# A two-layer encoder trunk on eight cores: three more weight buffers, the first norm's gains spread by matmul, spatial weights in long rows, v's layer norm on VectorE, and another TensorE order in the gating stage

## The chip, the cores and the metric

The kernel runs on the 8 NeuronCores of one Trainium2 chip. Cores 0 to 3 sit on one die, cores 4 to 7 on the other. Each core computes 128 rows of the output by itself and nothing is exchanged between cores. The metric is the device time in microseconds (us) of the slowest core. Engines are named as in the profile: PE is TensorE (PEld its weight loads), DVE is VectorE, ACT is ScalarE, POOL is GpSimd, SP is SyncE, whose queue issues every DMA of this kernel.

## What is computed

The reference, cut to what matters here. Sequence 1024, model width 1024, one layer with a gated MLP mixer and one with sliding-window attention, each followed by a SwiGLU feed-forward; every sub-layer sits between two RMS norms.

```python
def gmlp_mixer(hn, w_in, b_in, ln_g, ln_b, w_s, b_s, w_out):
    z = jax.nn.gelu(hn @ w_in + b_in)          # 1024 -> 4096
    u, v = jnp.split(z, 2, axis=-1)            # 2048 each
    v = layer_norm(v, ln_g, ln_b)              # mean and variance over 2048
    v = v.reshape(bsz, nb, 128, 8, 256)
    ws = jnp.where(gmlp_block_mask()[None], w_s, jnp.zeros_like(w_s))
    mixed = jnp.einsum('gij,bnjgd->bnigd', ws, v) + b_s.T[None, None, :, :, None]
    gated = u * mixed.reshape(bsz, seq, GMLP_HALF)
    return gated @ w_out                       # 2048 -> 1024

for layer in range(2):
    if layer == 1: k_band, v_band = shared_kv(h, kv_norm, w_kv, cos, sin)
    hn = rms_norm(h, norm_mix_pre[layer])
    mix = gmlp_mixer(hn, ...) if layer == 0 else swa_sink_mixer(hn, k_band, v_band, ...)
    h = h + rms_norm(mix, norm_mix_post[layer])
    ff = swiglu(rms_norm(h, norm_ffn_pre[layer]), f_w_gate_up[layer], f_w_down[layer])
    h = h + rms_norm(ff, norm_ffn_post[layer])
```

The layer norm of v needs statistics over all of v before any of it may be mixed along the sequence.

## The kernel before, in words

A core holds 128 own rows ("o") and, in layer 0, 64 halo rows ("h"), which its attention window needs. Every weight matrix is cut into 99 units of 128 x 2048 float32 (1 MiB). A unit is loaded by SP into one of four `raw` buffers. ACT copies it, rounded to fp32r, to `WH` (line L843, `hi(i)`, semaphore `w_hi`), DVE subtracts to get the rest, `WL` (L1047, `lo(i)`, semaphore `w_lo`), and PE multiplies with both. There are four WH and four WL buffers. A raw buffer is free for the next load when DVE has done `lo` of the unit in it; so units are loaded at most four ahead.

The stages that the change touches, in PE's order:

- Start: `keep_warm` issues transposes of the identity (L644); h is squared on ACT, its root is made on POOL, DVE multiplies h by the root and by the gain row `g_pre` (L1056, `normed`; g_pre is a DMA that writes the same 4 KB row to all 128 partitions), PE transposes (L587) and ACT/DVE split the result into `XS`.
- V part: units 0 to 7 make v in four slabs of 512 columns, two units each (`slab`; L508 halo rows, L501 own rows). Slab s writes PSUM banks s % 2 (own) and 2 + s % 2 (halo); slab s + 2 waits (`bank_free`, semaphore `proj_free`) until slab s is read out. The read-out of slab c: ACT copies half of the halo bank (L893, `shift_halo`), POOL adds the bias to it (L462, `shift_bias`), DVE adds own rows (L1110) and halo rows (L1112, signals `proj_free`), ACT applies gelu (L899, L901), DVE counts statistics (`count`, L1117 and L1119). On ACT, `shift_halo(c)` stands behind `hi(2c+4)`, so behind the landing of raw unit 2c+4.
- After the last V slab: `bn_aggr`, a root on POOL (L435, L437), then the layer norm of v: slice 0 on DVE (L1125 to L1133), slices 1 to 3 centred on DVE (L1139, L1140) and scaled on POOL (L470 to L473).
- U part: units 8 to 15 make u in four slabs. `mix(s)` (L615 to L617) multiplies slice s of v by the spatial weights, `gate(s)` (DVE, L1149 and L1151) forms u times mixed, `hidden_transposes(s)`, here T(s), transposes it (L602 own rows, L604 halo rows). Then units 16 to 23 multiply by w_out ("down").
- Feed-forward of layer 0 (units 24 to 56): 11 slabs, each followed by two own (L602) and two halo (L604) transposes.

Each engine runs its own instruction list in order; what stands in a list is written out by hand. The spatial weights come as four DMAs of 64 x 8 rows of 256 B (L368 to L371) into zeroed tiles:

```python
                sp.wait_ge(ws_zero, 2)
                lo, hi = slice(0, CHUNK), slice(CHUNK, P)
                sp.dma_start(ws_oo[lo, :, lo], ws_t[hi, :, hi]).then_inc(ws_loaded, 16)
```

Of the kernel before, what the change touches and what calls it, by code (L numbers as in the profile page):

```python
# [92 lines left out]
X_BEFORE = {(0, "h"): 0, (0, "o"): 1, (1, "h"): 3, (1, "o"): 4, (2, "h"): 6, (2, "o"): 7, (3, "o"): 9}  # L93
# [10 lines left out]
WARM_START = 30  # L104
# [32 lines left out]
def build_trunk(nc, x_own, x_halo, weights, gains, b_in, ln_gb, ws_t, bs_own, bs_halo, rope_own, rope_halo, mask,  # L137
# [21 lines left out]
    v_own = sb("v_own", [P, GMLP_HALF], at=at_hs + (GMLP_HALF // P) * 2 * TOK * 4)  # L159

# [28 lines left out]
    raw += [sb(f"raw{NR + r}", [P, UNIT], at=at_t + 4 * KB + r * 4 * UNIT) for r in range(NR_MORE)]  # L189
    bias = [sb(f"bias{r}", [P, BANK]) for r in range(4)]  # L190
# [13 lines left out]
    ws_ho = sb("ws_ho", [HALO, GROUPS, P])  # L204
    ws_hh = sb("ws_hh", [HALO, GROUPS, HALO])
# [11 lines left out]
    half = sb("half", [P, 1])  # L217
    st_own = sb("st_own", [P, N_V, 6])
# [25 lines left out]
    loaded = [sem(f"loaded{r}") for r in range(NR + NR_MORE)]  # L244
# [8 lines left out]
    pool_set, ident_done, ws_zero = sem("pool_set"), sem("ident_done"), sem("ws_zero")  # L253

# [4 lines left out]
    v_centred, v_hat, v_gain, v_normed = sem("v_centred"), sem("v_hat"), sem("v_gain"), sem("v_normed")  # L259
# [16 lines left out]
    def f(ap):  # L276
        return ap.bitcast(F32)
# [48 lines left out]
    with nc.Block() as block:  # L326

        @block.sync
        def _(sp):
# [50 lines left out]

            sp.dma_start(h_halo[:, :], x_halo).then_inc(x_loaded["h"], 16)
# [1069 lines left out]
```

## Time and profile before

| | us |
|---|---|
| time, median of 3 runs | 510.28 (509.94 to 510.33) |
| profiled execution, span of cores 0, 1, 2, 3 | 505.5, 503.0, 509.0, 502.5 |
| profiled execution, span of cores 4, 5, 6, 7 | 524.3, 519.9, 513.8, 517.8 |
| core 2: busy PE, DVE, ACT, POOL | 471.6, 344.1, 273.6, 66.3 |

In the profiled execution cores 4 to 7 had a lower granted TensorE clock over the whole span (0.88 to 0.94) than cores 0 to 3 (0.96 to 0.97), which makes its slowest core, 524.3 us, longer than any timed run. The trace is therefore read on cores 0 to 3. The longest of these, core 2, has a span of 509.0 us; the median of the timed runs is 1.3 us above it, and that difference is taken as what lies around the span. PE is busy 93% of core 2's span, so nearly all of the time is PE's own work plus its gaps.

### The profile page before, as it was taken

How to read it: one execution, taken by the hardware profiler on the slowest of the kernel's cores; microseconds unless marked ns; L12 is line 12 of the kernel's file. 1: busy time of each engine (PE TensorE's matmuls, PEld its weight loads, DVE VectorE, ACT ScalarE, POOL GpSimd, SP SyncE). 2: the span in 40 equal slices, each digit the busy share in tenths (PEclk: the TensorE clock that was granted, in tenths of full speed). 3: DMA queues.
4: the chain of work that ended last, by engine and by line, in shares of the span. 5: the costliest groups of instructions: out<-in, count | busy, mean ns of one | idle time of the engine just before them, and what ended most of it. 6: DMA issues, size and time to landing. Idle time of an engine off the chain costs nothing.

```text
span 524.3 us, 5376 instructions; the slowest of 8 cores (502.5 to 524.3 us)
## 1 busy us (share of the span) xinstructions
PE 497.1 (95%) x2102; PEld 392.0 (75%) x2102; DVE 343.1 (65%) x349; ACT 273.5 (52%) x306; POOL 69.0 (13%) x67
## 2 busy tenths in 40 slices
PE   5989979999999999999999999969899899999995
PEld 5868766676678777878787788757767788888884
DVE  2665669655244876766665555569975798777762
ACT  4563465534133575644645534565674776666640
POOL 4022238584001400000000000210000100000000
PEclk9888878888688899999999999989889988888887
DMA  8997796876442558956556566317956199999901
GB/s 254 245 298 219 235 274 242 223 209 200 161 160 81 164 202 245 350 207 234 202 201 217 194 231 240 90 71 227 322 173 241 29 350 330 347 342 349 341 34 41
DMA packets 21385, 115.07 MB, mean 219 GB/s; under 512 B 4784, under 2 KB 4912, under 8 KB 8816
## 3 DMA queue, kind: packets, MB, share of 16 engines
q1 hardware_dynamic: 21360, 114.73, 66.4%
q8 instruction: 17, 0.28, 0.2%
q14 instruction: 8, 0.07, 0.0%
HBM read 114.19 MB, written 0.52 MB: 219 GB/s over the span
## 4 chain that ended last, share of the span: by engine, by line
PE 73%; DVE 8%; DMA 6%; ACT 4%; SPq 4%; POOL 2%; issue 2%; DVEq 0%; POOLq 0%; ACTq 0%
PE ps L501 45%; PE ps L508 17%; DMA raw<-weights 5%; DVE WL L1047 2%; PE ps L602 2%; ACT WH L843 2%; PE ps L604 2%; PE ps L587 1%; DMA h_own<-x_own 1%; PE ps L616 1%; SPq L370 1%; PE ps L615 1%; PE ps L617 1%; PE ps L781 1%; ACT xn_own L858 1%
## 5 line engine op out<-in xcount | busy, mean ns | idle before, releaser
L1047 DVE TENSOR_TENSOR WL<-raw,WH 128x2048 fp32r<-128x2048 f32 x98 | 223.3, 2288 | 95.1 <-ACT WH L843 95.1
L843 ACT ACTIVATE WH<-raw 128x2048 fp32r<-128x2048 f32 x98 | 187.3, 1913 | 110.1 <-PE ps L501 77.6
L501 PE MATMUL ps<-WH,XS 128*128 128x512 f32 (+1 forms) x496 | 135.5, 418 | 0.2
L501 PEld LDWEIGHTS ps<-WH,XS 128*128 128x128 f32 x496 | 101.7, 210 | 20.7 <-issue 0.9
L501 PE MATMUL ps<-WL,XS 128*128 128x512 f32 (+1 forms) x248 | 71.3, 413 | 0.0
L501 PE MATMUL ps<-WH,HS 128*128 128x512 f32 x240 | 65.1, 418 | 0.0
L501 PEld LDWEIGHTS ps<-WL,XS 128*128 128x128 f32 x248 | 50.8, 207 | 10.0
L501 PEld LDWEIGHTS ps<-WH,HS 128*128 128x128 f32 x240 | 49.6, 207 | 9.9
L508 PE MATMUL ps<-WH,XS 128*128 128x512 f32 (+1 forms) x160 | 47.0, 419 | 5.7 <-DVE v_halo L1112 5.0
L508 PE MATMUL ps<-WL,XS 128*128 128x512 f32 (+1 forms) x160 | 44.6, 403 | 0.0
L508 PEld LDWEIGHTS ps<-WH,XS 128*128 128x128 f32 x160 | 30.8, 203 | 14.9 <-DVE v_halo L1112 5.9
L508 PEld LDWEIGHTS ps<-WL,XS 128*128 128x128 f32 x160 | 31.7, 202 | 6.4 <-DVE WL L1047 0.2
L501 PE MATMUL ps<-WL,HS 128*128 128x512 f32 x120 | 35.2, 419 | 0.0
L501 PEld LDWEIGHTS ps<-WL,HS 128*128 128x128 f32 x120 | 24.7, 207 | 5.1
L442 POOL TENSOR_SCALAR y_ms_h<-y_ssq_h 64x1 f32<-64x1 f32 x2 | 0.4, 183 | 194.3 <-ACT xn_halo L862 194.3
L893 ACT ACTIVATE shift<-ps 64x512 f32<-64x512 f32 x19 | 11.2, 590 | 25.8 <-PE ps L501 25.8
L442 POOL TENSOR_SCALAR y_ms_o<-y_ssq_o 128x1 f32<-128x1 f32 x4 | 0.8, 191 | 171.4 <-ACT xn_own L871 171.4
L462 POOL TENSOR_TENSOR shift<-shift,bias 64x512 f32<-64x512 f32 x8 | 16.7, 2086 | 48.9 <-ACT shift L893 48.9
L508 PE MATMUL ps<-WH,HS 128*128 128x512 f32 x76 | 22.9, 427 | 0.0
L508 PE MATMUL ps<-WL,HS 128*128 128x512 f32 x76 | 21.8, 411 | 0.0
L644 PE MATMUL ps<-ident 128*128 128x128 f32 x130 | 17.0, 292 | 1.5 <-POOL ident L428 1.5
L508 PEld LDWEIGHTS ps<-WH,HS 128*128 128x128 f32 x76 | 15.2, 206 | 4.3 <-issue 1.2
(163 smaller groups left out, 466.3 us busy)
## 6 DMA issues: line engine op xcount, KB each, us to landing
raw<-weights SPq DMA_DIRECT2D x98, 1024.0 KB, 7.6
g_pre<-gains SPq DMA_DIRECT2D x4, 512.0 KB, 7.0
bias<-b_in SPq DMA_DIRECT2D x8, 256.0 KB, 14.9
ln<-ln_gb SPq DMA_DIRECT2D x8, 256.0 KB, 10.5
g_post<-gains SPq DMA_DIRECT2D x4, 512.0 KB, 10.2
raw<-weights SPq DMA_DIRECT2D x2, 512.0 KB, 9.0
h_own<-x_own SPq DMA_DIRECT2D x1, 512.0 KB, 6.3
g_q<-gains SPq DMA_DIRECT2D x1, 512.0 KB, 10.3
```

What stands on the lines that cost most here:

```text
L370: sp.dma_start(ws_ho[:, :, lo], ws_t[lo, :, hi]).then_inc(ws_loaded, 16)
L462: nc.gpsimd.tensor_tensor(shift[c % 2][:, :], shift[c % 2][:, :], bias[c % 4][0:HALO, :], ALU.add).then_inc(shift_biased, 1)
L501: mm = nc.tensor.matmul(dst, own_part(x, k, part), w[u % NW][:, slot * width:(slot + 1) * width], start=k == first, stop=k == last)
L508: mm = nc.tensor.matmul(dst, x[:, k, P:2 * P], w[u % NW][:, slot * width:(slot + 1) * width], start=k == first, stop=k == last)
L587: mm = nc.tensor.transpose(view[:, i, :], src[0:r, k * P:(k + 1) * P], ident[0:r, 0:r])
L602: mm = nc.tensor.transpose(dst[:, 0:P], u_own[r][:, i * P:(i + 1) * P], ident[:, :])
L604: mm = nc.tensor.transpose(dst[:, P:TOK], u_halo[r][:, i * P:(i + 1) * P], ident[0:HALO, 0:HALO])
L615: nc.tensor.matmul(ps[:, MIX, c], ws_oo[:, g, :], v_own[:, w], start=True, stop=False)
L644: nc.tensor.transpose(ps[:, bank, 0:P], ident[:, :], ident[:, :])
L843: nc.scalar.activation(WH[i % NW][:, :], raw[r][:, :], ACT.Copy).then_inc(w_hi, 1)
L893: nc.scalar.activation(shift[e % 2][:, :], ps[HALO:P, 2 + j % 2, :], ACT.Copy).then_inc(shifted, 1)
L1047: nc.vector.tensor_tensor(WL[i % NW][:, :], raw[raw_use(i)[0]][:, :], f(WH[i % NW][:, :]), ALU.subtract).then_inc(w_lo, 1)
```

## The change

Six edits, all up to the end of the gating stage, except that the transposes of layer 0's feed-forward use the same helper and tiles.

1. Three more raw buffers (`NR_FIRST`), which lie in the space of HS and v_own and are used once, for units 4, 5 and 6; a table `RAW` says which buffer a unit uses. The two extra buffers of the last stages are used from unit 63 instead of 64.
2. The gain row of the first norm is loaded as one row of 4 KB, PE multiplies it with a row of ones into PSUM banks 1 and 3, and DVE reads it there. Own rows go before halo rows at the start. 20 + 40 identity transposes stand around this instead of 30.
3. The spatial weights come in two DMAs of 2 KB and 4 KB rows to staging tiles, behind unit 6 instead of behind unit 8, and POOL copies them into place (4 copies) between its bias adds of V slabs 2 and 3.
4. All four slices of v's layer norm are made on DVE, one per U slab; POOL's part and `centre` are gone. On ACT, gelu is split so that its own half goes ahead of the second `hi`.
5. PE's order in the U part: slab s, T(s-1), mix(s), instead of slab s, T(s-2), mix(s-1).
6. The halo tile of u is padded with 64 zero rows, so that its transposes are 128 x 128.

```diff
+NR_FIRST = 3
-WARM_START = 30
+WARM_START = 40
+G0_BANKS = (1, 3)
+def raw_plan():
+    ring, wide = list(range(NR)), [NR + r for r in range(NR_MORE)] + list(range(NR))
+    plan, uses, last = [], {}, {}
+    for i in range(UNITS):
+        if i < NR:
+            r = i
+        elif i < NR + NR_FIRST:
+            r = NR + NR_MORE + i - NR
+        elif i < U_MORE:
+            r = ring[(i - NR - NR_FIRST) % NR]
+        else:
+            r = wide[(i - U_MORE) % (NR + NR_MORE)]
...
+    u_pad = [sb(f"u_halo{r}", [P, BANK]) for r in range(2)]
+    u_halo = [u_pad[r][0:HALO, :] for r in range(2)]
...
             def load_spatial():
-                sp.wait_ge(ws_zero, 2)
-                sp.dma_start(ws_oo[lo, :, lo], ws_t[hi, :, hi]).then_inc(ws_loaded, 16)
...
+                sp.wait_ge(x_tr, 3)
+                sp.dma_start(ws_st[:, :, :], ws_own).then_inc(ws_loaded, 16)
+                sp.dma_start(ws_st_h[:, :, :, :], ws_halo).then_inc(ws_loaded, 16)
...
+            def place_spatial():
+                pool.wait_ge(ws_loaded, 32)
+                nc.gpsimd.tensor_copy(ws_oo[lo, :, lo], ws_st[lo, :, :]).then_inc(ws_placed, 1)
...
             for c in range(N_V):
                 shift_bias(c)
+                if c == N_V - 2:
+                    place_spatial()
...
-                        mm = nc.tensor.transpose(dst[:, P:TOK], u_halo[r][:, i * P:(i + 1) * P], ident[0:HALO, 0:HALO])
+                        mm = nc.tensor.transpose(dst[:, P:2 * P], u_pad[r][:, i * P:(i + 1) * P], ident[:, :])
...
             pe.wait_ge(ident_done, 1)
+            keep_warm(0, WARM_START // 2)
+            pe.wait_ge(ones_set, 1)
+            pe.wait_ge(g_row_loaded, 16)
+            for o, b in enumerate(G0_BANKS):
+                nc.tensor.matmul(ps[:, b, :], ones[:, :], g_pre[0:1, half_of(o)], start=True, stop=True).then_inc(g_spread, 1)
             keep_warm(0, WARM_START)
...
-            pe.wait_ge(ws_loaded, 16 * 4)
+            pe.wait_ge(ws_placed, 4)
+            pe.wait_ge(ws_zero, 4)
             for s in range(N_U):
                 bank_free(S_U + s)
                 slab(S_U + s, U_U + 2 * s)
-                if s >= 2:
-                    if s >= 3:
-                        pe.wait_ge(hs_lo, s - 2)
-                    hidden_transposes(s - 2)
                 if s >= 1:
-                    mix(s - 1)
+                    if s >= 2:
+                        pe.wait_ge(hs_lo, s - 1)
+                    hidden_transposes(s - 1)
+                mix(s)
...
             for s in range(N_U):
                 c = S_U + s
                 lo(2 * c + NW)
-                add_bias(c)
-                if s >= 2:
-                    hidden_lo(s - 2)
-                if s + 2 < N_V:
-                    centre(s + 2)
+                bias_own(c)
+                if s + 1 < N_V:
+                    layer_norm(s + 1)
+                bias_halo(c)
                 if s >= 1:
-                    gate(s - 1)
+                    hidden_lo(s - 1)
+                gate(s)
                 lo(2 * c + 1 + NW)
```

How the order moves, at two places. First PE's list in the U part before, from behind slab 2 of u (slabs 0 to 3) on; u_own_70 is the first u tile, u_halo_72 its halo tile, and the waits are the semaphores above.

```order
L602 MATMUL ps<-ident,u_own_70 128x128 [waits hidden]
L604 MATMUL ps<-ident,u_halo_72 128x64
...
L615 MATMUL ps<-v_own,ws_oo 128x256 [waits hidden,v_normed]
L616 MATMUL ps<-v_halo,ws_ho 128x256
L617 MATMUL ps<-v_halo,ws_hh 64x256
...
L508 MATMUL ps<-WH_55,XS 128x512 [waits w_hi,proj_free]
```

The same place of the list after the change, behind slab 1 of u; u_own_73 and u_halo_75 are the same two tiles under new numbers.

```order
L625 MATMUL ps<-ident,u_own_73 128x128 [waits hidden]
L627 MATMUL ps<-ident,u_halo_75 128x128
...
L638 MATMUL ps<-v_own,ws_oo 128x256 [waits hidden,v_normed]
L639 MATMUL ps<-v_halo,ws_h 128x256
L640 MATMUL ps<-v_halo,ws_h 64x256
...
L531 MATMUL ps<-WH_53,XS 128x512 [waits w_hi,proj_free]
```

What moved: T(0) and mix(1) stood behind slab 2 of u and now stand behind slab 1, so mix(0) stands behind slab 0 instead of slab 1, and the halo transposes are 128 wide.

Second, SP's list before, from unit 4 on (raw_49 to raw_52 are the four ring buffers).

```order
L362 DMA raw_49<-weights 128x2048 [waits w_lo]
L362 DMA raw_50<-weights 128x2048 [waits w_lo]
L338 DMA bias_96<-b_in 128x512
L362 DMA raw_51<-weights 128x2048 [waits w_lo]
L345 DMA ln_103<-ln_gb 128x512 x2
L345 DMA ln_104<-ln_gb 128x512 x2
L362 DMA raw_52<-weights 128x2048 [waits w_lo]
L338 DMA bias_97<-b_in 128x512
L362 DMA raw_49<-weights 128x2048 [waits w_lo]
L368 DMA ws_oo<-ws_t 64x8x64 [waits ws_zero]
```

And after, from unit 4 on (raw_64 to raw_66 are the three new buffers).

```order
L380 DMA raw_64<-weights 128x2048
L357 DMA bias_101<-b_in 128x512
L380 DMA raw_65<-weights 128x2048
L357 DMA bias_102<-b_in 128x512
L380 DMA raw_66<-weights 128x2048
L385 DMA ws_st<-ws_own 128x512 [waits x_tr]
L386 DMA ws_st_h<-ws_halo 64x1024
L387 DMA bs_o<-bs_own 128x8
L388 DMA bs_h<-bs_halo 64x8
L380 DMA raw_49<-weights 128x2048 [waits w_lo]
L364 DMA ln_108<-ln_gb 128x512 x2
```

What moved: units 4 to 6 no longer wait for a `w_lo`, the spatial weights stand ahead of unit 7, and the layer norm's rows (`ln`) stand behind it.

## Rows read from the trace of the kernel before

**Rows 1.** Cores: span and mean granted TensorE clock.

```profile
core 2: 509.0 us, clock 0.962
core 3: 502.5 us, clock 0.961
```

**Rows 2.** Core 2, PE's waits up to 180 us: total, times, longest.

```profile
PE ps L508 <- DVE v_halo L1112: 3.7, 2, 3.0
PE ps L508 <- ACT WH L843: 3.2, 1, 3.2
PE ps L602 <- DVE u_halo L1151: 3.1, 1, 3.1
```

**Rows 3.** Core 2, start: start us, us, engine, line, op [idle before].

```profile
1.55 5.67 PE L644 MATMUL ps<-ident 128*128 128x128 f32 x30 [1.55 <-POOL ident L428]
...
10.20 1.28 DVE L1056 SCALAR_TENSOR_TENSOR xn_halo<-h_halo,h_rstd_h,g_pre 64x1024 f32<-64x1024 f32 x1 [10.20 <-DMA g_pre<-gains]
...
11.54 1.06 ACT L906 ACTIVATE WH<-raw 128x1024 fp32r<-128x1024 f32 x1 [4.04 <-DMA raw<-weights]
```

**Rows 4.** Core 2, conversions of raw units 2, 3, 4, 6, 8, and a spatial DMA issue.

```profile
20.18 1.92 ACT L843 ACTIVATE WH<-raw 128x2048 fp32r<-128x2048 f32 x1 [1.23 <-DMA raw<-weights]
...
23.14 1.92 ACT L843 ACTIVATE WH<-raw 128x2048 fp32r<-128x2048 f32 x1 [1.04 <-DMA raw<-weights]
...
28.25 1.92 ACT L843 ACTIVATE WH<-raw 128x2048 fp32r<-128x2048 f32 x1 [3.19 <-DMA raw<-weights]
...
36.79 1.92 ACT L843 ACTIVATE WH<-raw 128x2048 fp32r<-128x2048 f32 x1 [0.60 <-DMA raw<-weights]
36.84 12.36 SPq L370 DMA_DIRECT2D ws_ho<-ws_t  x1
...
54.47 1.91 ACT L843 ACTIVATE WH<-raw 128x2048 fp32r<-128x2048 f32 x1 [1.92 <-DMA raw<-weights]
```

**Rows 5.** Core 2, from V slab 3's read-out to v's layer norm, and a POOL multiply.

```profile
68.64 0.58 ACT L893 ACTIVATE shift<-ps 64x512 f32<-64x512 f32 x1
...
68.77 2.29 DVE L1047 TENSOR_TENSOR WL<-raw,WH 128x2048 fp32r<-128x2048 f32 x1 [1.86 <-ACT WH L843]
...
69.29 2.89 POOL L462 TENSOR_TENSOR shift<-shift,bias 64x512 f32<-64x512 f32 x1 [9.46 <-ACT shift L893]
...
76.80 0.75 POOL L435 TENSOR_SCALAR v_rstd_own<-mv_own 128x1 f32<-128x1 f32 x1 [4.62 <-DVE mv_halo L1174]
...
79.56 1.70 DVE L1131 SCALAR_TENSOR_TENSOR v_own<-v_own,v_rstd_own,ln 128x512 f32<-128x512 f32 x1 [1.41 <-POOL v_rstd_halo L437]
...
81.19 0.73 DVE L1133 SCALAR_TENSOR_TENSOR v_halo<-v_halo,v_rstd_halo,ln 64x512 f32<-64x512 f32 x1
...
86.14 6.57 POOL L470 TENSOR_TENSOR v_halo<-v_halo,ln 64x512 f32<-64x512 f32 x1
```

**Rows 6.** Core 2, PE: first mixing, slab after it, T(0), down unit after T(3).

```profile
83.77 0.59 PE L615 MATMUL ps<-v_own,ws_oo 128*128 128x256 f32 x2
...
87.32 1.19 PE L508 MATMUL ps<-WH,XS 128*128 128x512 f32 x4
...
99.81 0.33 PE L602 MATMUL ps<-ident,u_own 128*128 128x128 f32 x1 [3.12 <-DVE u_halo L1151]
...
145.75 1.20 PE L508 MATMUL ps<-WH,HS 128*128 128x512 f32 x4
```

**Rows 7.** Core 2, windows: busy us by engine, then PEclk, DMA share, GB/s.

```profile
74.00:78.00 4.00, 4.00 (x12) 3.15 (x11) 3.93 (x7) 3.39 (x3) 1.12 (x2) 0.57 0.66 180
101.00:113.00 12.00, 12.00 (x29) 6.70 (x29) 6.42 (x9) 3.09 (x4) 11.70 (x8) 0.57 0.73 218
200.00:300.00 100.00, 99.64 (x436) 78.73 (x435) 65.57 (x69) 53.51 (x60) 0.00 (x0) 1.00 0.67 229
```

**Rows 8.** Core 2, PE: feed-forward transposes, the slabs around them, four 128 x 128 transposes.

```profile
213.24 0.27 PE L602 MATMUL ps<-ident,u_own 128*128 128x128 f32 x1
...
214.11 1.20 PE L508 MATMUL ps<-WH,XS 128*128 128x512 f32 x4
...
223.32 0.27 PE L602 MATMUL ps<-ident,u_own 128*128 128x128 f32 x1
...
386.73 0.60 PE L769 MATMUL ps<-ident,prob 128*128 128x128 f32 x4
387.25 0.41 PE L771 MATMUL ps<-ident,prob 64*64 64x64 f32 x4
```

More of the change, by code:

```diff
@@ L134, in ffn_down_slots, with build_trunk @@
     return [(UK * (i // 2) + s, 1 - i % 2) for s in range(UK)]
[L137 removed]
+def build_trunk(nc, x_own, x_halo, weights, gains, b_in, ln_gb, ws_own, ws_halo, bs_own, bs_halo, rope_own, rope_halo, mask,
                 sinks, out):
@@ L159, in build_trunk @@
     v_own = sb("v_own", [P, GMLP_HALF], at=at_hs + (GMLP_HALF // P) * 2 * TOK * 4)
+    raw_first = [sb(f"raw{NR + NR_MORE + r}", [P, UNIT], at=at_hs + r * 4 * UNIT) for r in range(NR_FIRST)]
     XQ = sb("XQ", [P, KT, 2 * P], F32R, at=at_hs)
@@ L217, in build_trunk @@
     half = sb("half", [P, 1])
+    ones = sb("ones", [1, P])
     st_own = sb("st_own", [P, N_V, 6])
@@ L242, in build_trunk @@
     sem = nc.alloc_semaphore
-    loaded = [sem(f"loaded{r}") for r in range(NR + NR_MORE)]
+    loaded = [sem(f"loaded{r}") for r in range(NR + NR_MORE + NR_FIRST)]
     w_hi, w_lo, unit_done = sem("w_hi"), sem("w_lo"), sem("unit_done")
@@ L347, in load_unit @@
             def load_unit(i):
-                r = raw_use(i)[0]
+                r, _, before = RAW[i]
                 if U_MORE <= i < U_MORE + NR_MORE:
@@ L352, in load_unit @@
                 else:
-                    before = i - (NR if i < U_MORE else NR + NR_MORE)
-                    if before >= 0:
+                    if before is not None:
                         sp.wait_ge(w_lo, before + 1)
@@ L429, in _ @@
                                     base=0, pattern=[[-1, P]], channel_multiplier=1).then_inc(ident_done, 1)
+            nc.gpsimd.memset(ones[:, :], 1.0).then_inc(ones_set, 1)
             nc.gpsimd.memset(ws_oo[:, :, :], 0.0).then_inc(ws_zero, 1)
-            nc.gpsimd.memset(ws_ho[:, :, :], 0.0).then_inc(ws_zero, 1)
+            nc.gpsimd.memset(ws_h[:, :, CHUNK:P], 0.0).then_inc(ws_zero, 1)
+            for r in range(2):
+                pool.wait_ge(ws_zero, 2 + r)
+                nc.gpsimd.memset(u_pad[r][HALO:P, :], 0.0).then_inc(ws_zero, 1)
+            pool.wait_ge(ws_zero, 4)
             def root(value, ms, rstd, mean_done, root_done, count, scale):
@@ L885, in hidden_hi @@
                 act.wait_ge(hid_tr, e + 1)
-                nc.scalar.activation(hid_hs(e, slice(0, hid_psum(e)[3])), hid_psum(e)[0], ACT.Copy).then_inc(hs_hi, 1)
+                view, _, _, tok = hid_psum(e)
+                nc.scalar.activation(hid_hs(e, slice(0, tok)), view[..., 0:tok], ACT.Copy).then_inc(hs_hi, 1)
             def shift_halo(e, j, u):
```

186 lines of the change are left out of this document (92 added, 94 removed).

## The prediction

> **What bounds the kernel now.** The first view is the table of cores: in the profiled execution core 2 is the longest of the undisturbed die [rows 1], so the sum is made on core 2, span 509.0 us; the median of the runs shown, 510.28 us, is 1.3 us above it. PE is busy 471.6 us of that span, so the time is PE's work plus its gaps. The second view is PE's waits: up to 180 us they are read-outs of the V slabs that come late (3.7 us), a conversion that waits for its weights (3.2 us), and T(0), which waits 3.1 us for the gate of u [rows 2]. The third is the windows. After T(0)'s wait the granted clock of the stretch 101 to 113 us is 0.57, which is mostly the lower of its two levels (1.2 GHz instead of 2.4), so 0.43 x 12 = 5.2 us of work are lost there; after the 3.0 us wait for a V slab's read-out (the longest of the first kind [rows 2]) the stretch 74 to 78 us shows 0.57 as well, 1.7 us lost [rows 7]. PE idled just before each fall. From 200 to 300 us PE is busy 99.64 of 100 us with DVE at 66 and DMA at 0.67 [rows 7], so whatever PE saves in the feed-forward is saved in the end.
>
> Why are the gaps there? The DMA. Units 2 and 3 are converted 2.96 us apart, units 3 and 4 with one bias load between them 5.11 us apart, but from unit 6 to unit 8 it takes 17.7 us for 3.25 MiB, two units, four layer-norm rows and a bias [rows 4]. SP sits 12.36 us in one issue of the spatial weights [rows 4]. ACT cannot read out V slab 2 before it has converted unit 8, so late weights become late statistics, and mix(0) starts at 83.77 us [rows 6].
>
> **The start.** First weights are converted at 11.54 us and g_pre has landed at 10.20 us [rows 3]; without its 512 KB both come about 1.5 us earlier (half of 2.96 us). The 30 warm transposes take 5.67 us [rows 3]; twice as many, the last 40 of them faster once the clock is up, end at 11 to 13 us, so PE is ready for the own transposes no earlier than that, and unit 1 starts 0 to 2 us earlier than now. I take this at nothing in the sum, because what follows is tied to the DMA and not to PE: its cover is PE's wait ahead of mix(0), worked out below; without that cover it would be worth 1 us.
>
> **Loads and statistics.** Unit 6 was converted at 36.79 us [rows 4]. In the new list 1.5 us of g_pre are gone ahead of it and one bias (0.7 us at a unit's rate, 2.15 us by 5.11 - 2.96; I take 1.4) is added: 36.7 us. Behind it stand the spatial rows (0.5 MiB, 1.5 us), unit 7 (3.0), the layer-norm rows (1 MiB: 3.0 us at a unit's rate, 8.6 us as four biases of 2.15; I take 5, nearer to the unit) and unit 8 (3.0): 49.2 us, bounds 47.2 and 52.8, against 54.47 us. The new buffers themselves cost nothing and let units 4 to 6 be queued at once, so the queue does not run dry.
>
> From there the lists decide. Durations are those of rows 4 and 5: conversion 1.92, shift 0.58, `lo` 2.29, a bias add, a gelu or a count half of 512 columns about 0.7, as L1133's 0.73. ACT: hi(8) to 51.1, shift(2) to 51.7. DVE: lo(8) to 53.4. POOL's bias add cannot run beside `lo`: started at 69.29 beside a `lo` of 68.77 it took 2.89 us, ending 1.1 us after it [rows 5]; so to 54.6. DVE's halo add ends at 55.3, ACT's hi(9) at 56.6, hi(10) at 59.1, shift(3) at 59.7; count(2) and lo(10) hold DVE to 62.5; bias and gelu of V slab 3's own half to 63.9; hi(11), now behind that gelu, to 65.8; its halo gelu to 66.4; lo(11) to 68.1; count(3) to 69.4; means to 69.8. From the start of POOL's root to the start of L1131 took 76.80 to 79.56, 2.8 us [rows 5]; then 1.5 us for the second pair of the layer norm (1.7 + 0.73 if POOL disturbs it [rows 5]). So v_normed(0) stands at 74.0 us (71.6 to 78), where before it was 81.9.
>
> **POOL's copies.** They have no row. Below they are a short bias add, above a blocked one: 1.2 to 2.9 us each, four of them, between 54.6 and 59.4 or 66. They sit ahead of POOL's last V bias add, which is needed at about 63; I take 6 us, which hides beside hi(11) and costs nothing. PE, though, holds u's slab 0 until they are done. V is four slabs of 9.2 us [rows 8] from a start near 14 us, with a few us of waits for read-outs: it ends at about 51.5 to 54.5, so PE waits some 3 to 7 us there, ends slab 0 at 67 to 73, and waits again until 74.0 for mix(0). Both waits are covered by the same date, 74.0.
>
> **The U part.** On core 2 from mix(0) at 83.77 to the down unit behind T(3) at 145.75 it is 62.0 us [rows 6]. After the change the same stretch holds one slab more, 223.32 - 214.11 = 9.2 us [rows 8]. It loses T(0)'s wait, 3.1 us: gate(0) is then made under slab 1 of u, since DVE has ahead of it one `lo`, two bias adds and one norm slice (2.3 + 1.4 + 2.9 = 6.6 us from 74.0 on) and mix(0) itself ends at 77.6, while slab 1 lasts 9.2 us more. It loses the slow stretch of 5.2 us and gains a new one behind mix(0)'s wait, which I put at 3.4 us between 1.7 and 5.2 [rows 7]. And the padded transposes: two own and two halo ones take 214.11 - 213.24 = 0.87 us, while four 128 x 128 ones in a row take 387.25 - 386.73 = 0.52 us [rows 8]. So a pair goes from 0.43 to 0.26, and T(0) to T(3), 16 pairs, save 2.8 us (0 to 3.5). DVE's layer-norm slices (2.9 us each, four operations of 0.73) would be late next, but under slabs 1 to 3. Sum: 62.0 + 9.2 - 3.1 - 5.2 + 3.4 - 2.8 = 63.5, so the down unit starts at 74.0 + 63.5 = 137.5 instead of 145.75, gain 8.2 us.
>
> **The feed-forward.** 11 groups at 0.35 us, 3.9 us, straight on PE's path.
>
> **Later.** Unit 63 now waits for the value tiles; it is due much later and costs nothing (3 us, one unit's load, if it were due at once). Total 8.2 + 3.9 = 12.1 us: 509.0 - 12.1 = 496.9, plus 1.3: **498.2 us**.
>
> A rule speaks against the padding. Rows first: a pair of transposes takes 0.43 us when one has 64 rows and 0.26 us when both have 128 [rows 8], and I go by these. The Trainium skill, TensorEngine Tiling (Array Packing), Theoretical Speedup, says that a dimension of at most 64 can run up to twice as fast in smaller tiles, by which padding gives speed away, and the time would be that of the third rival; the same page, Key Properties, says that changing the tiling mode drains the engine, of which the 0.43 against 0.26 us may be a sign.
>
> **Rivals.**
> - *The weights are on time.* If units 8 to 10 land when ACT asks, shift(3) follows V's end at 51.5 us and v_normed(0) comes 14 to 15 us later, 66 instead of 74: 490 us. For it: loads of 1 MiB 2.96 us apart. Against it: 11 units and some 3 MiB more are due ahead of shift(3), which at 2.96 us each is 42 us from a start near 4 us at best.
> - *The layer-norm rows are slow.* At 8.6 us they put unit 8 at 52.8, and with the whole 5.2 us of low clock: 498.2 + 3.6 + 1.8 = 503.6 us. For it: 5.11 us for a unit and a bias.
> - *Padding costs.* If full-width halo transposes cost what an own one does in the mixed pair, 0.26 + 0.26 against 0.43 to 0.46, each of 38 pairs loses 0.06 instead of gaining 0.17: 498.2 + 6.7 + 2.3 = 507.2 us. Against it: the four in 0.52 us.
> - *Slower: POOL starves.* POOL's multiply at 86.14 took 6.57 us beside DVE [rows 5]. Four copies of 6.57 us end at 80.9; the last V bias add, halo add, gelu, count, means, root and norm add 9.4 us, so mix(0) at 90.3, 16 us later than forecast: 514.5 us. It decides from copies of some 5.8 us each on. Against it: DVE has single `lo` operations there, not two in a row.
> - *No effect,* the gap only moves to mix(0) and the low clock with it: about 510.
>
> **How the numbers follow.** Forecast case 0.52, its own range 494 to 503. Weights on time 0.13; slow rows 0.14; padding costs 0.06; POOL starves 0.09; no effect 0.03; faster still 0.03. A measurement of this kernel tells about 0.2% (1 us) from no change. Faster 0.88, same 0.03, slower 0.09. The range leaves out the slower case and part of the fastest: 488.5 to 507.
>
> **What the profile after would show.** Unit 8 converted at 47 to 53 us; mix(0) at 72 to 78 with a DVE wait of 1 to 8 us ahead of it and a low clock behind it; a wait for the POOL copies at u's slab 0; no wait at T(0); eight transposes in about 1.05 us, four in 0.52; the stage's down unit at 136 to 142. Wrong would be: mix(0) without a wait, a copy above 3 us, halo transposes at 0.2 us or more, or a new wait in the attention stage behind unit 63.

## The result: 504.8 us, less than half of the gain that was forecast

| | before | after |
|---|---|---|
| time, median | 510.11 us (509.21 to 510.33, 4 runs) | 504.82 us (502.81 to 506.34, 4 runs) |
| ratio | | 0.9883, 95% interval 0.9857 to 0.9909 |

The gain is 5.3 us where 12.1 were forecast. The time lies inside the forecast's range (488.5 to 507) and outside the range of its likeliest case (494 to 503).

Runs in which the cores of one die show a lower granted clock than the others take longer and are left out of every figure below, except that e5 to e8 have no other runs, so there the mean span of cores 4 to 7 stands instead, with a clock of 0.93 to 0.94 in e5's profile. The table of cores of the kernel after is of an execution of 504.37 us. Core 2, on which the sum was made, fell from 509.0 [rows 1] to 500.7; the longest is now core 5.

```profile
core 0: 499.6 us, clock 0.963
core 1: 499.7 us, clock 0.959
core 2: 500.7 us, clock 0.966
...
core 5: 502.6 us, clock 0.959
```

PE's waits on core 2 after the change (total, times, longest), those up to 180 us. They answer to [rows 2]: the wait for T(0)'s gate is gone, and there are two that did not exist, 4.9 us for POOL's copies ahead of u's slab 0 and 7.3 us for the first normed slice ahead of mix(0).

```profile
PE ps L638 <- DVE v_halo L1178: 7.3, 1, 7.3
...
PE ps L531 <- POOL ws_h L495: 4.9, 1, 4.9
PE ps L531 <- DVE v_halo L1157: 3.0, 1, 3.0
```

The way to that first slice, core 2 (start us, us, engine, line, op, then the idle time before it and what ended it). First ACT's conversions of units 6, 7 and 8 (answering to [rows 4]), then POOL, then DVE from V slab 3's bias add to the norm (answering to [rows 5]).

```profile
39.21 1.92 ACT L867 ACTIVATE WH<-raw 128x2048 fp32r<-128x2048 f32 x1 [1.42 <-DMA raw<-weights]
...
44.62 1.90 ACT L867 ACTIVATE WH<-raw 128x2048 fp32r<-128x2048 f32 x1
...
53.19 1.92 ACT L867 ACTIVATE WH<-raw 128x2048 fp32r<-128x2048 f32 x1 [6.15 <-DMA raw<-weights]
```

```profile
55.66 2.89 POOL L484 TENSOR_TENSOR shift<-shift,bias 64x512 f32<-64x512 f32 x1 [11.06 <-ACT shift L918]
58.50 0.60 POOL L490 COPY ws_oo<-ws_st 64x512 f32<-64x512 f32 x1
...
60.40 0.61 POOL L495 COPY ws_h<-ws_st_h 64x512 f32<-64x512 f32 x1
```

```profile
66.79 0.68 DVE L1151 TENSOR_TENSOR v_own<-ps,bias 128x512 f32<-128x512 f32 x1
...
69.97 2.29 DVE L1078 TENSOR_TENSOR WL<-raw,WH 128x2048 fp32r<-128x2048 f32 x1 [1.91 <-ACT WH L867]
...
73.48 0.26 DVE L1212 BATCH_NORM_AGGREGATE mv_own<-st_own 128x2 f32<-128x24 f32 x1
...
76.71 1.68 DVE L1176 SCALAR_TENSOR_TENSOR v_own<-v_own,v_rstd_own,ln 128x512 f32<-128x512 f32 x1 [1.41 <-POOL v_rstd_halo L459]
78.31 0.73 DVE L1178 SCALAR_TENSOR_TENSOR v_halo<-v_halo,v_rstd_halo,ln 64x512 f32<-64x512 f32 x1
```

ACT stood still for 6.15 us until unit 8 landed, so slab 2's read-out began at 55.0 us and the first slice was ready at 79.0 us. The `lo` at 69.97 (unit 11) stands between V slab 3's bias adds and its count.

PE on core 2: mix(0), T(0)'s first transpose, and the third down unit, which is the point that [rows 6] show at 145.75 us. Behind it the windows (busy us of PE, PEld, DVE, ACT, POOL, then the granted clock, DMA share, GB/s).

```profile
79.10 1.22 PE L638 MATMUL ps<-v_own,ws_oo 128*128 128x256 f32 x2 [7.27 <-DVE v_halo L1178]
...
97.63 0.27 PE L625 MATMUL ps<-ident,u_own 128*128 128x128 f32 x1
...
143.96 1.07 PE L531 MATMUL ps<-WH,HS 128*128 128x512 f32 x4
```

```profile
74.00:79.00 5.00, 0.00 (x0) 0.00 (x0) 3.59 (x5) 0.00 (x0) 3.58 (x5) 0.53 0.00 2
79.00:86.00 7.00, 6.90 (x13) 2.78 (x14) 6.20 (x9) 3.06 (x3) 0.00 (x0) 0.50 0.54 82
86.00:92.00 6.00, 6.00 (x16) 4.68 (x17) 3.83 (x5) 0.00 (x0) 0.00 (x0) 0.55 0.93 370
92.00:98.00 6.00, 6.00 (x30) 4.94 (x29) 2.46 (x2) 2.08 (x2) 0.00 (x0) 1.00 0.96 286
```

A pair of mixing matmuls takes 1.22 us at 79.10 and took 0.59 at full clock [rows 6]. The granted clock is 0.50 and 0.55 over the 13 us behind the wait (the lower level), so 0.50 x 6.9 + 0.45 x 6, some 6.1 us of work, are lost. The stage's third down unit starts at 143.96 instead of 145.75 us: of the 8.2 us forecast for this stage core 2 got 1.8.

The feed-forward's transposes on core 2, answering to [rows 8]: two own and two halo ones from 210.42 to 210.77, 0.35 us instead of 0.87, and from group to group 9.56 us instead of 10.08.

```profile
210.42 0.27 PE L625 MATMUL ps<-ident,u_own 128*128 128x128 f32 x1
210.53 0.27 PE L627 MATMUL ps<-ident,u_halo 128*128 128x128 f32 x1
210.64 0.27 PE L625 MATMUL ps<-ident,u_own 128*128 128x128 f32 x1
210.74 0.27 PE L627 MATMUL ps<-ident,u_halo 128*128 128x128 f32 x1
210.77 1.18 PE L531 MATMUL ps<-WH,XS 128*128 128x512 f32 x4
...
219.98 0.27 PE L625 MATMUL ps<-ident,u_own 128*128 128x128 f32 x1
```

### The profile page after: what moved, and what is told of

It is laid out like the page before. It is cut to its first block, busy times and chain, and to the rows that moved or that the text cites. A ratio compares the mean times of both kernels' runs of the same rounds, so it can differ in the third digit from the quotient of the medians.

```text
span 502.6 us, 5448 instructions; the slowest of 8 cores (496.2 to 502.6 us)
## 1 busy us (share of the span) xinstructions
PE 467.3 (93%) x2136; PEld 371.6 (74%) x2136; DVE 350.7 (70%) x356; ACT 273.2 (54%) x306; POOL 40.7 (8%) x62
## 4 chain that ended last, share of the span: by engine, by line
PE 57%; DVE 15%; DMA 13%; ACT 6%; issue 3%; POOL 2%; SPq 2%; DVEq 0%; POOLq 0%; ACTq 0%
PE ps L524 28%; PE ps L531 17%; DMA raw<-weights 13%; DVE WL L1078 8%; ACT WH L867 3%; PE ps L667 3%; SPq L364 2%; PE ps L639 1%; PE ps L638 1%; PE ps L640 1%; PE ps L805 1%; PE ps L625 1%; PE ps L627 1%; PE ps L675 1%; ACT XS L906 1%
## 5 line engine op out<-in xcount | busy, mean ns | idle before, releaser
L524 PE MATMUL ps<-WH,XS 128*128 128x512 f32 (+1 forms) x496 | 126.4, 397 | 0.4 <-ACT XS L906 0.2
L524 PEld LDWEIGHTS ps<-WH,XS 128*128 128x128 f32 x496 | 94.2, 194 | 20.2 <-issue 0.8
L524 PE MATMUL ps<-WL,XS 128*128 128x512 f32 (+1 forms) x248 | 66.1, 388 | 0.0
L524 PE MATMUL ps<-WH,HS 128*128 128x512 f32 x240 | 59.5, 390 | 0.0
L531 PE MATMUL ps<-WH,XS 128*128 128x512 f32 (+1 forms) x160 | 46.4, 414 | 10.2 <-POOL ws_h L495 8.5
L524 PEld LDWEIGHTS ps<-WL,XS 128*128 128x128 f32 x248 | 46.6, 190 | 9.5
L524 PEld LDWEIGHTS ps<-WH,HS 128*128 128x128 f32 x240 | 44.9, 188 | 9.3
L531 PEld LDWEIGHTS ps<-WH,XS 128*128 128x128 f32 x160 | 29.9, 198 | 18.7 <-POOL ws_h L495 8.9
L531 PE MATMUL ps<-WL,XS 128*128 128x512 f32 (+1 forms) x160 | 42.5, 388 | 0.0
L531 PEld LDWEIGHTS ps<-WL,XS 128*128 128x128 f32 x160 | 30.2, 192 | 6.3
L524 PEld LDWEIGHTS ps<-WL,HS 128*128 128x128 f32 x120 | 22.4, 188 | 4.7
L667 PE MATMUL ps<-ident 128*128 128x128 f32 x160 | 23.2, 312 | 1.6 <-POOL ident L445 1.6
L667 PEld LDWEIGHTS ps<-ident 128*128 128x128 f32 x160 | 21.6, 163 | 4.0 <-issue 2.1
L531 PE MATMUL ps<-WH,HS 128*128 128x512 f32 x76 | 20.7, 395 | 0.0
L906 ACT ACTIVATE XS<-ps 128x512 fp32r<-128x512 f32 x11 | 6.4, 597 | 21.0 <-PE ps L610 20.9
L531 PEld LDWEIGHTS ps<-WL,HS 128*128 128x128 f32 x76 | 14.3, 188 | 3.0
```

The lines of the kernel that those rows point to most:

```text
L524: mm = nc.tensor.matmul(dst, own_part(x, k, part), w[u % NW][:, slot * width:(slot + 1) * width], start=k == first, stop=k == last)
L531: mm = nc.tensor.matmul(dst, x[:, k, P:2 * P], w[u % NW][:, slot * width:(slot + 1) * width], start=k == first, stop=k == last)
L667: nc.tensor.transpose(ps[:, bank, 0:P], ident[:, :], ident[:, :])
L906: nc.scalar.activation(xs_part(n, t, ks, 0), view, ACT.Copy).then_inc(x_hi, 1)
```

## The experiments

The theory to be tested: the padding gives what was gained, and the rest of the change gives nothing or costs, because PE now asks for mix(0) one slab earlier while the first normed slice still comes at 79 us; the wait and the low clock behind it eat the gain. The main rival: the change's parts are each good, and the loss lies in one of the new loads or copies.

### 1 and 2. The padding alone, and everything but the padding

Run e3_before_pad is the kernel before with wide halo transposes only:

```diff
-    u_halo = [sb(f"u_halo{r}", [HALO, BANK]) for r in range(2)]
+    u_pad = [sb(f"u_halo{r}", [P, BANK]) for r in range(2)]
+    u_halo = [u_pad[r][0:HALO, :] for r in range(2)]
...
-  mm = nc.tensor.transpose(dst[:, P:TOK], u_halo[r][:, i * P:(i + 1) * P], ident[0:HALO, 0:HALO])
+  mm = nc.tensor.transpose(dst[:, P:2 * P], u_pad[r][:, i * P:(i + 1) * P], ident[:, :])
```

> The kernel before with one part of the change alone: the halo transposes of the hidden tiles are 128 wide (four zeroed banks' lower halves, tiles 256 apart in PSUM). Theory A (mixed 64/128-row transposes are what was slow): each of 38 pairs goes from 0.43 to about 0.22 us, 22 x 0.21 + 16 x 0.21 = 8 us less T(0)'s part that its wait swallows: 510.1 to 502 to 503.5 us, which is more than the whole change gave. Rival B (the 0.52 us per group seen in the changed kernel is due to something else, for example earlier buffers): 507 us or more.

Measured: ratio 0.9844 (0.9809 to 0.988) to the kernel before, some 502 us. Theory A. This one part, put into the kernel before, gives 8 us, at least as much as the whole change (5.3 us; the two intervals overlap). A group of four transposes takes 0.35 us in its trace too (core 2, 203.29 to 203.64 us).

Run e4_after_nopad has the same line turned round in the changed kernel.

> The changed kernel with the halo transposes back at 64 wide. Theory A: a group of four transposes takes 0.87 us again instead of 0.35, the feed-forward loses 11 x 0.52 = 5.7 us and T(0) to T(3) 16 x 0.2 = 3.2 us: 513 to 514 us, slower than the kernel before. Rival B (their time hides in other waits of PE): 505 to 508 us.

Measured: ratio 1.0097 (1.0061 to 1.0134), some 515 us: slower than the kernel before. Theory A, 1 us or so further than expected, which nothing here explains. In the trace a group takes 0.87 us again (core 2, 214.63 to 215.50):

```profile
214.63 0.27 PE L625 MATMUL ps<-ident,u_own 128*128 128x128 f32 x1
214.84 0.27 PE L627 MATMUL ps<-ident,u_halo 64*128 64x64 f32 x1
215.04 0.33 PE L625 MATMUL ps<-ident,u_own 128*128 128x128 f32 x1
215.30 0.27 PE L627 MATMUL ps<-ident,u_halo 64*128 64x64 f32 x1
215.50 1.20 PE L531 MATMUL ps<-WH,XS 128*128 128x512 f32 x4
```

Each transpose starts 0.20 to 0.26 us after the one ahead of it where wide and narrow ones alternate, and 0.11 us after it where all are wide. Narrow ones in a row are not slow either. In the attention stage of the kernel before, four 64 x 64 transposes start at 387.25 us [rows 8], and the next group follows 0.35 us later, so they start every 0.09 us:

```profile
387.60 0.66 PE L769 MATMUL ps<-ident,prob 128*128 128x128 f32 x4
```

So it is the change from one width to the other that costs time. To put the own transposes first and the halo ones behind them, without padding, was not run.

Together the two runs say: without the padding the change costs 1.0% (5 us); with it, it is some 0.4% (2 us) behind the padding alone, which is less than the intervals can tell from nothing.

### 3. PE's order put back

Run e2_mix_later is the changed kernel with mix(s - 1) behind slab s again:

```diff
-                if s >= 1:
-                    if s >= 2:
-                        pe.wait_ge(hs_lo, s - 1)
-                    hidden_transposes(s - 1)
-                mix(s)
+                if s >= 2:
+                    if s >= 3:
+                        pe.wait_ge(hs_lo, s - 2)
+                    hidden_transposes(s - 2)
+                if s >= 1:
+                    mix(s - 1)
```

> The changed kernel with PE's order of the U part as it was before (slab s, T(s-2), mix(s-1)), and ScalarE's and VectorE's lists with it; layer norm stays on VectorE. Theory A (the gain was eaten by PE's wait ahead of mix(0) and the low clock behind it, 7.3 + 5.5 us on core 2): u's slab 1 covers the wait, mix(0) follows it without one, and the time falls to 493 to 498 us; the 4.9 us wait for the POOL copies stays, with a low clock behind it. Rival B (VectorE, with four layer-norm operations a slice, now makes gate(0) late, so T(0) waits 3 us or more as it did before): 499 to 503 us. Rival C (the new order pays in the end, by mixes that are done before the down units): 505 us or more.

Measured: ratio 0.981 (0.976 to 0.9859), some 500 us, against 0.9883 (0.9857 to 0.9909) for the change: the new order costs some 0.7%, 3 to 4 us, and the two intervals only just meet. Run e6 against e5, below, shows it more clearly, with 7.9 us. Rival C is out. The size is rival B's. Its mechanism isn't what core 2 shows: T(0) at 99.78 us starts without a wait of 3 us there, and mix(0) follows u's slab 1 at 84.77 us without one. On other cores a part of it is there, one slab later: T(1) waits up to 4.1 us for its gate, on core 4 (at 114.85 us), which is the longest core of that execution. The largest wait left is the one at u's slab 0, on core 2 9.8 us instead of 4.9:

```profile
PE ps L531 <- POOL ws_h L495: 9.8, 1, 9.8
```

So theory A's mechanism is right and its size too large: the wait at u's slab 0 is now bare. The run holds every edit but the new order, and is not to be told from the padding alone (0.981 against 0.9844); what the other edits bring together is within the noise.

### 4. The layer-norm rows moved

```diff
-                if i == 8:
+                if i == 10:
                     load_ln(0)
                     load_ln(1)
```

> The changed kernel with one move: the first four layer-norm rows (1 MiB) stand behind unit 9 in SP's list instead of ahead of unit 8. Theory A (the list sets the date of the statistics): unit 8 is converted at 48 to 49 us instead of 53.2 on core 2, the first slice of v is normed 3 to 5 us earlier (74 to 76 us instead of 79.0), PE's 7.3 us wait ahead of mix(0) shrinks by as much, and the time falls from 504.8 to 500 to 502 us. Rival B (the rows only delay units 10 and 11 instead, which ScalarE must convert ahead of its read-outs of V slab 3): unit 8 early, first slice still at 78 to 80 us, 504 to 505.5 us.

Measured: 503.73 us median, ratio 0.9879 (0.9853 to 0.9905), the same as the change's. ACT on core 2, conversions of units 8, 9 and 10:

```profile
47.40 1.90 ACT L867 ACTIVATE WH<-raw 128x2048 fp32r<-128x2048 f32 x1
...
53.86 1.90 ACT L867 ACTIVATE WH<-raw 128x2048 fp32r<-128x2048 f32 x1
...
63.77 1.92 ACT L867 ACTIVATE WH<-raw 128x2048 fp32r<-128x2048 f32 x1 [7.50 <-DMA raw<-weights]
```

Unit 8 is converted 5.8 us earlier, at 47.40 and without a wait, but now unit 10 stands behind the rows, ACT waits 7.50 us for it, and slab 3's read-out stands behind that. On cores 0, 2 and 7 mix(0) starts at 80.2, 80.3 and 79.2 us as before (rival B), on the other five at 73.4 to 77.5 (theory A). The slowest core sets the time, so nothing is gained. Whichever unit follows the layer-norm rows is late; it has to be one that nobody waits for. The windows of this run show how slowly the loads move then (core 2, clock, DMA share and GB/s at the end), and the packets of the second stretch with their sizes:

```profile
44.00:47.00 3.00, 3.00 (x15) 2.46 (x15) 1.19 (x2) 2.46 (x3) 1.06 (x1) 1.00 1.08 180
47.00:50.00 3.00, 3.00 (x15) 2.49 (x14) 2.99 (x3) 2.83 (x3) 0.09 (x1) 1.00 1.00 117
```

```profile
DMA packets 163, 0.35 MB, mean 117 GB/s; under 512 B 18, under 2 KB 18, under 8 KB 154
```

The DMA engines are full and move 117 to 180 GB/s; in the changed kernel, in the stretch 28 to 32 us, they move 375:

```profile
28.00:32.00 4.00, 4.00 (x19) 3.34 (x18) 0.09 (x1) 2.02 (x2) 0.00 (x0) 1.00 0.98 375
```

```profile
DMA packets 322, 1.50 MB, mean 375 GB/s; under 512 B 33, under 2 KB 33, under 8 KB 176
```

A layer-norm load is 128 copies of a 2 KB row, a unit has 8 KB rows. But the length of the rows is not what made the stretch slow. The fast one has 143 packets (176 - 33) of 2 KB to under 8 KB, the slow one 136 (154 - 18), so in number they are alike. A packet held one of the 16 engines for 0.19 us in the fast stretch (0.98 x 16 x 4 / 322) and for 0.29 us in the slow one (1.00 x 16 x 3 / 163), where more of them are short. Nor is it the copying of one row to all partitions: in the kernel before, from 16 to 22 us, the bias loads of the same kind are the only ones with 2 KB rows, and 384 GB/s are moved:

```profile
DMA packets 411, 2.30 MB, mean 384 GB/s; under 512 B 42, under 2 KB 42, under 8 KB 159
```

The Trainium skill, Perfetto Trace Analysis, DMA Optimizations, says that transfers under 2 KB carry a large overhead and that going from 2 KB to 4 or 8 KB can raise the throughput much; the 375 and 384 GB/s beside many 2 KB packets speak against that as the cause here. Why the same kind of load is fast in one stretch and slow in another stays open.

### 5 to 7. POOL's copies earlier, in both orders, and the statistics first

The times of the next four kernels (e5 to e8) are the mean span of cores 4 to 7 over all executions, beside 511.1 us for the kernel before on the same cores (run means scatter by 0.8 to 1.8 us, 8 to 11 runs each). A mean over four cores is not the time of the slowest of eight, so they are held against the expectations as ratios.

```diff
-                if c == N_V - 2:
+                if c == 1:
                     place_spatial()
```

> The changed kernel with POOL's four copies of the spatial weights behind the bias add of V slab 1 instead of slab 2. Theory A (the prediction's: both waits of PE end with the same date, that of the first normed slice): the wait at u's slab 0 (3.6 to 9.3 us) goes, the one ahead of mix(0) grows by as much, to 11 to 16 us, mix(0) stays at 78 to 80 us, and the time stays at 504 to 506 us. Rival B (POOL's copies also delay the statistics, by its bias add of V slab 3): mix(0) 1 to 3 us earlier, 502 to 503.5 us.

Measured: 504.4 us, as a ratio 0.987, against 0.988 and 0.989 for the changed kernel in two other calls. The time is theory A's, and mix(0) starts at 77.2 to 81.0 us. But the wait ahead of it did not grow to 11 to 16 us. On core 5 (waits, total, times, longest):

```profile
PE ps L638 <- DVE v_halo L1178: 7.5, 1, 7.5
PE ps L531 <- DVE v_halo L1157: 6.4, 1, 6.4
```

At u's slab 0 PE now waits 1.9 to 8.0 us for the read-out of V slab 2, which frees that slab's banks and itself hangs on unit 8. Two things ended at almost the same time there; the profile names only the later one. So theory A is right in the time and wrong in the waits.

> Mix one slab later (as in the run with the old PE order, 501.8 us) and POOL's copies behind the bias add of V slab 1. Theory A (the 4 to 11 us wait at u's slab 0 is now bare, as u's slab 1 covers the statistics): without it slab 1 ends at about 75 us and mix(0) waits for the first slice at 79 for 3 to 4 us, so about half of the wait is gained: 496 to 499 us. Rival B (slab 1 then waits for units 10 and 11, converted at 60 to 69 us, so nothing is gained): 501 to 503 us.

The kernel is e2's with e5's edit. Measured: 496.5 us, 14.6 less than the kernel before and 7.9 less than e5. As a ratio that is 0.971, some 496 us: theory A. PE still waits up to 8.6 us for V slab 2's read-out.

Run e7 puts the two late links right as well: the layer-norm rows behind unit 9, and V slab 3's read-out ahead of units 10 and 11 on ACT and DVE.

```diff
             for c in range(N_V + N_U):
+                if c == N_V - 1:
+                    shift_halo(c, c, 2 * c)
+                    gelu_own(c)
+                    gelu_halo(c)
+                    hi(2 * c + NW)
+                    hi(2 * c + 1 + NW)
+                    continue
                 hi(2 * c + NW)
                 shift_halo(c, c, 2 * c)
```

On DVE, `lo` of unit 10 stands behind the count of V slab 3 and `lo` of unit 11 behind the norm of the first slice.

> As the one before, and the layer-norm rows behind unit 9, and ScalarE and VectorE do the read-out, gelu and count of V slab 3 ahead of the conversions of units 10 and 11. Theory A (what made the first normed slice late is the two units' conversions in the lists ahead of the statistics, and the layer-norm rows ahead of unit 8): the first slice is normed at 68 to 73 us instead of 79, PE has no wait above 2 us between 45 and 85 us, and the time falls to 490 to 495 us. Rival B (the weights' landings bind: units 10 and 11 come at 62 to 70 us whatever the lists do, and PE waits for them in u's slab 1): a wait of 3 us or more for a conversion there, 496 to 499 us.

Measured: 487.6 us, 23.5 less than the kernel before; as a ratio 0.954, some 487 us. Theory A, and 3 us beyond its range. Against e6 the run moves the rows and reorders the lists of ACT and of DVE at once, and which of the three gives the 8.9 us was not taken apart; the rows alone, moved in the changed kernel, gave nothing (e1).

### 8. The clock ahead of mix(0)

In the changed kernel, between u's slab 0 and mix(0):

```diff
                     hidden_transposes(s - 1)
+                else:
+                    keep_warm(TR, WARM_MIX)
                 mix(s)
...
+WARM_MIX = 55
```

> The changed kernel with 55 extra 128x128 transposes of the identity on PE between u's slab 0 and mix(0), which fill 6 of the 6 to 9 us that it waits there. Theory A (5 to 5.5 us are lost after that wait to the lower granted clock): mix(0) takes 3.7 us instead of 6.7, the slab after it 9.2 instead of 11.9, the time falls to 499.5 to 501.5 us. Rival B (the clock after the wait is not what the transposes change, or is hidden in later waits): 503.5 to 505.5 us.

Measured: 502.3 us, 2.1 less than e5, which stands for the changed kernel here (the standard error of the difference is 0.8 us). As a ratio that is 0.983, some 501 us, in theory A's range, but the gain over e5 is less than the 3.3 to 5.3 us that the theory asks for. On core 5, mix(0) and T(0), first in e5, then here, and the windows of the mixing and of the slab behind it:

```profile
79.20 1.22 PE L638 MATMUL ps<-v_own,ws_oo 128*128 128x256 f32 x2 [7.47 <-DVE v_halo L1178]
...
96.40 0.27 PE L625 MATMUL ps<-ident,u_own 128*128 128x128 f32 x1
```

```profile
79.94 0.70 PE L639 MATMUL ps<-v_own,ws_oo 128*128 128x256 f32 x2 [0.78 <-DVE v_halo L1181]
...
92.82 0.28 PE L626 MATMUL ps<-ident,u_own 128*128 128x128 f32 x1
```

```profile
79.90:83.70 3.80, 3.76 (x13) 1.67 (x13) 3.80 (x4) 0.98 (x2) 0.00 (x0) 1.00 0.61 107
83.70:93.00 9.30, 9.30 (x42) 7.64 (x43) 8.37 (x10) 4.01 (x3) 0.00 (x0) 1.00 1.02 215
```

From mix(0) to T(0) it takes 12.9 us (79.94 to 92.82) instead of 17.2 (79.20 to 96.40), with the clock at 1.00: 4.3 us, a little less than theory A's 5 to 5.5. Cores 6 and 7 show the same, 12.9 us. Core 4 does not. There the slice came 1.20 us after the last extra transpose, the clock of the stretch 80 to 84 us was 0.80, and the way to T(0) took 16.0 us, against 17.0 in e5. At the end the mean span of cores 4 to 7 is 5.0 us shorter than e5's in the profiled executions (500.5 against 505.5), and only 2.1 us shorter over all executions. Whether the other executions lose it as core 4 does stays open.

### 9 to 12. The control, the raw buffers, the combination, a shorter warm-up

> The changed kernel itself, beside the others of this call on the same chip. Both theories: a ratio of 0.986 to 0.991 to the kernel before, and undisturbed cores 5 to 7 us shorter than its.

Measured: ratio 0.9892 (0.9867 to 0.9916).

Run f2 sets the extra buffers to none, and the two of the last stages back to unit 64:

```diff
-U_MORE = U_O + 1
+U_MORE = U_O + 2
...
-NR_FIRST = 3
+NR_FIRST = 0
```

> The changed kernel without its three extra raw buffers (four in the ring, from unit 4 on each load waits for a `lo`). Theory A (the prediction's: the buffers only let the queue be filled early; the landings of unit 8 and of the layer-norm rows are what counts): unit 8 is converted within 1.5 us of 53.2 us and the time is within 1.5 us of the changed kernel's. Rival B (the DMA queue runs dry while SP waits for `lo` of units 0 to 2): unit 8 converted 3 us or more later, 508 us or more.

Measured: ratio 0.9886 (0.9866 to 0.9906), unit 8 converted at 53.51 us on core 2. Theory A: three more buffers are worth nothing here.

> The combination again (mix one slab later, copies and layer-norm rows moved, V slab 3 read out ahead of units 10 and 11), beside the changed kernel on the same chip. Theory A (its cores were 23.5 us shorter than those of the kernel before on the undisturbed die): undisturbed cores 14 to 18 us shorter than the changed kernel's, median 487 to 493 us, no wait of PE above 2 us between 45 and 85 us. Rival B (part of that was the state of that chip): 494 to 498 us.

Measured: 490.95 us median, ratio 0.9576 (0.956 to 0.9592), 3.2% (16 us) below f1's. It beats both kernels. PE's waits on its core 7 in the start and the gating stage, and DVE's end of the statistics there:

```profile
PE ps L531 <- DVE v_halo L1169: 2.0, 1, 2.0
```

```profile
60.53 0.67 DVE L1176 BATCH_NORM_STATS2 st_halo<-v_halo 64x6 f32<-64x512 f32 x1
...
68.42 0.73 DVE L1190 SCALAR_TENSOR_TENSOR v_halo<-v_halo,v_rstd_halo,ln 64x512 f32<-64x512 f32 x1
```

The first slice is ready at 69.2 us instead of 79.0, on core 2 at 74.7. Cores 1, 2, 4 and 6 have a longer wait for a read-out of V, 3.2 to 4.7 us, which ends before 38 us. Mix(0) starts at 73.4 us (73.0 to 78.9 over the cores), straight behind u's slab 1, and on no core does PE wait 1.5 us or more for it.

```diff
-            keep_warm(0, WARM_START)
+            keep_warm(0, WARM_START_2)
...
+WARM_START_2 = 16
```

> The combination with 16 instead of 40 transposes in the second group of warm-ups, so that the own transposes start at about 9.6 us instead of 12.2. Theory A (with no wait of PE left in the stage, an earlier start of the first slab is no longer covered): everything up to the down units 1 to 1.5 us earlier and the time 1 to 1.5 us below the combination's. Rival B (units 2 and 3, landing at 18.5 us and later, or the read-outs of V then wait, as the prediction held of the changed kernel): within 0.5 us of it.

Measured: ratio 0.9579 (0.9562 to 0.9595), the same as f3's. Rival B: the own transposes start at 9.11 us (core 4) instead of 12.35 (core 4 of f3), 3 us earlier, and the end does not move. PE waits for weights instead, on core 2 4.5 us for a conversion in u's slab 1.

## Why the forecast was right in sign and half wrong in size

**What bounds the kernel: right.** Late weights, late statistics, a late mix(0), and the low clock behind a wait. Experiments e2, e7 and e8 bear them out together. The prediction's list of PE's waits leaves out the longest one, at the start (total, times, longest). After the change 1.5 us of it are left, as identity transposes fill that time, and the first V slab starts at 13.98 us instead of 14.46.

```profile
PE ps L587 <- DVE xn_halo L1056: 5.1, 2, 4.3
```

**The date of the first normed slice: wrong, and the step that failed.** Forecast 74.0 us (71.6 to 78), measured 79.0 on core 2. Of the 5.0 us, 4.0 stood already at unit 8's conversion, 53.2 us instead of 49.2 and beyond the upper bound of 52.8. Two terms make them up. Unit 6 was 2.5 us late (39.21 against 36.7), ahead of any layer-norm row: unit 2 was converted 1.5 us earlier than before, as forecast (18.68, before 20.18), but unit 3, which now has a bias load directly ahead of it, 0.6 us later (23.74, before 23.14). From unit 6 to unit 8 it took 14.0 us instead of the 12.5 forecast, so the layer-norm rows, taken at 5 us, took about 6.5 if all of that is theirs; moving them moved unit 8 by 5.8 us, and more is possible, as its landing is hidden there. The prediction had a hint of it: its own 17.7 us from unit 6 to unit 8 leave 9.6 us for these rows (17.7 - 2 x 2.96 - 2.15), some of which the spatial rows may have taken. The case that came is by its numbers the second rival, slow rows with the whole low clock: unit 8 at 52.8, 503.6 us, chance 0.14. That is in part luck, as the rival wants rows of 8.6 us, and more than half of unit 8's delay arose ahead of them.

**POOL's copies: size wrong, answer right.** 0.6 us each, 2.5 in all, where 1.2 to 2.9 each and 6 in all were forecast. PE's wait for them was forecast at 3 to 7 us and is 4.9 on core 2 (3.6 to 9.3 over the cores). That it is covered was right (e5 gains nothing that a run tells), but the cover at u's slab 0 was not the copies alone: the read-out of V slab 2 ends there too.

**The U part: the shape right, one term too small.** T(0)'s wait is gone, as forecast. From the first slice to the third down unit it took 64.9 us (143.96 - 79.04) against 63.5. The low clock cost 6.1 us instead of 3.4 (2.7 more), T(0) to T(3) took 0.88 us each instead of 1.05 (0.7 less); 0.6 us less are not assigned. What the forecast did not ask is what the same parts would give in PE's old order. There u's slab 1 covers the slice's date, and the new order turns out 3 to 4 us dearer (e2), 7.9 with the copies early (e5 against e6). Whether the new order would gain with the statistics first, as in e7, was not run.

**The feed-forward: right, too small.** 0.52 us a group instead of 0.35, so 11 groups give 5.7 us instead of 3.9. The price of a wide pair was taken as 0.26 us from four transposes in [rows 8]; here they start every 0.11 us and the matmul behind the group starts 0.03 us after the last, so the group takes 3 x 0.11 + 0.03, some 0.35 us. The rival that padding costs is out (e3, e4). It is the alternation that is slow, not the narrow transpose (0.09 us each in a row). The Trainium skill, TensorEngine Tiling (Array Packing), Key Properties, says that a change of the tiling mode drains the engine; by that rule the trace agrees, with 0.20 to 0.26 us a transpose against 0.11. The gain that the same page's Theoretical Speedup sees in small tiles was not had here, where they alternate with full ones.

**The start, the buffers, unit 63: right as far as tested.** The buffers give nothing (f2), and there is no new wait of PE in the attention stage. The gain row by matmul was not put back by itself. The sentence that the earlier start would be worth 1 us without its cover is not borne out: in the combination it gives nothing (f4), as other waits cover it then.

**The sum on core 2:** 12.1 forecast, less 5.0 (date), less 1.4 (U part), plus 1.8 (feed-forward) is 7.5; the span gave 8.3, and 0.8 us are not assigned. That the time fell by 5.3 only is the choice of the core. Core 2 was 4 us above the mean of its die before (509.0 against 505.0), with mix(0) at 83.77 us where cores 0, 1 and 3 had it at 81.58, 77.85 and 77.57, so an earlier slice had most to give there. After the change core 5 is 1.9 us longer than core 2. Which core is late changes from run to run, so the time of the slowest moved by less than core 2 did.

## What to carry to other kernels

When a change asks for a result one stage earlier, date the result before pricing the gain: what the new order brings is bounded by that date, and a wait just ahead of short matmuls costs its length and several us of half clock behind it. Put a part that saves work on the bound engine in alone first; here one line of it was worth at least as much as the whole. In a list of loads, follow what stands behind the slow ones down to the next thing that the critical chain needs, for moving them only hands the wait on.

## What the runs showed of the hardware that was not expected

- 128 x 128 float32 transposes in a row start every 0.11 us; alternating with 64 x 64 ones every 0.20 to 0.26 us. Narrow ones in a row start every 0.09 us, so it is the alternation that is dear.
- With the DMA engines full (share 0.98 to 1.08), they moved 117 to 180 GB/s in one stretch and 375 in another, with much the same number of packets of 2 KB to under 8 KB in both (136 in 3 us, 143 in 4 us). The cause is open.
- POOL copies a 64 x 512 block in 0.60 us with no `lo` beside it, and the fourth copy took 0.61 us though a `lo` began 0.13 us after it (60.40 and 60.53 us), while POOL's bias add of the same size took 2.89 us beside a `lo` that had begun before it.
- 55 transposes of the identity in front of a dated wait kept the granted clock at 1.00 and shortened the 17.2 us behind it to 12.9 (core 5); where the wait outlasted them by 1.20 us (core 4) the clock fell to 0.80 and it took 16.0.
